# Weights laid out block by block in DRAM, and a ring of six weight blocks instead of five

### Which function is being tuned?

```
q, k, v, u = in_proj(rms_norm(x, g_mix_pre), w_in)            # w_in 1024 x 2560, u = ga * sigmoid(gb)
a = band_attention(q, k, v, bias)                             # 8 heads x 64, 9 chunks of 64 frames
c = silu(group_layer_norm(depthwise_conv(u, w_dw), ...))      # 512 channels, width 31
x = x + rms_norm(concat(rms_norm(a), rms_norm(c)) @ w_out)    # w_out 1024 x 1024
mk, mv = rms_norm(mem) @ wk, rms_norm(mem) @ wv               # 256 memory tokens
x = x + rms_norm(attention(rms_norm(x) @ wq, mk, mv) @ wo)    # 4 heads x 256
x = x + rms_norm(square(relu(rms_norm(x) @ w_up)) @ w_down)   # 1024 -> 4096 -> 1024
```

### Which lines change?

The host lays all weights out in one DRAM tensor, block by block, in the order in which a block lies in SBUF: 128 partitions, and for each of them 4,096 float32 values that follow one another. A block's load from the weights then reads 16 KB in one piece for each partition, where it read eight pieces of 2 KB. The ring has six places instead of five, so the place and the release that each load waits for are worked out anew. The scratch of the dynamic transfers is set to 4,096 bytes instead of 16,384; that leaves the SBUF for the sixth place. Loads of copies, and everything else, stay as they were.

```diff
-NSLOT = 5
+NSLOT = 6
...
+WEIGHTS = (["q", "k", "v", "ga", "gb"] + ["%s%d" % (w, n) for w in ("wout", "wq", "wk", "wv", "wo") for n in range(2)]
+           + ["up%d" % c for c in range(8)] + ["dn%d%d" % (c, half) for c in range(4) for half in range(2)])
...
-    nc = bass.Bass("TRN2", target_bir_lowering=False)
+    nc = bass.Bass("TRN2", target_bir_lowering=False, dynamic_dma_scratch_size=4096)
...
-    w_in = dt_in("w_in", [D, 2560]).ap()
-    w_out = dt_in("w_out", [D, D]).ap()
...
-    wup = dt_in("wup", [D, 4096]).ap()
-    wdn = dt_in("wdn", [4096, D]).ap()
+    wts = dt_in("wts", [len(WEIGHTS), 128, 4096]).ap()
...
-    def kview(w, c0):
-        return w.rearrange("(kc p) c -> p kc c", p=128)[:, :, c0:c0 + 512]
...
     def block_source(w):
-        if w in W_IN:
-            return kview(w_in, W_IN[w])
...
-        return kview(W_SQ[w[:2]], int(w[2]) * 512)
+        return wts[WEIGHTS.index(w)]
...
                     if source_of(g, w) == "copy":
                         load(out=ring[n][:].rearrange("p a b -> p (a b)"), in_=copy_of[w]).then_inc(ring_sem[n], 16)
                     else:
-                        load(out=ring[n][:], in_=block_source(w)).then_inc(ring_sem[n], 16)
+                        load(out=ring[n][:].rearrange("p a b -> p (a b)"), in_=block_source(w)).then_inc(ring_sem[n], 16)
...
+def _blocks(weights):
+
+    tiled = []
+    for w in weights:
+        rows, cols = w.shape
+        b = w.reshape(rows // D, 8, 128, cols // 512, 512).transpose(0, 3, 2, 1, 4)
+        tiled.append(b.reshape(-1, 128, 4096))
+    return np.ascontiguousarray(np.concatenate(tiled, axis=0))
```

More of the change, by code:

```diff
@@ L656, in build @@
     sc = dt_out("sc", [30, 512]).ap()
-    def kview(w, c0):
-        return w.rearrange("(kc p) c -> p kc c", p=128)[:, :, c0:c0 + 512]
-    W_IN = {"q": 0, "k": 512, "v": 1024, "ga": 1536, "gb": 2048}
-    W_SQ = {"wk": wk, "wv": wv, "wq": wq, "wo": wo}
     copies = nc.dram_tensor("copies", [len(SAVED), 128, 4096], BF16, kind="Internal").ap()
@@ L2013 @@
     common = {
-        "mem": f(mem_prompt)[0], "w_in": f(w_in)[0], "w_out": f(w_out)[0], "wq": f(w_mem_q)[0], "wk": f(w_mem_k)[0],
-        "wv": f(w_mem_v)[0], "wo": f(w_mem_o)[0], "wup": f(w_ffn_up)[0], "wdn": f(w_ffn_down)[0],
+        "mem": f(mem_prompt)[0], "wts": _blocks([f(w)[0] for w in (w_in, w_out, w_mem_q, w_mem_k, w_mem_v, w_mem_o, w_ffn_up,
+                                                                  w_ffn_down)]),
         "gfm": np.ascontiguousarray(gfm), "gac": np.ascontiguousarray(gac), "wdw": wdw, "bdw": bdw,
```

### What does the profiler show before the change?

The page is one execution under the profiler, slowest core; times in us unless marked ns, Lnnn a source line. Parts: engine busy times, 40 slices in busy tenths (PEclk is TensorE's granted clock), DMA queues, the critical chain, the costliest instruction groups (busy, mean ns, idle before and its releaser), DMA issues.

```text
span 1230.6 us, 20615 instructions; the slowest of 8 cores (1226.2 to 1230.6 us)
## 1 busy us (share of the span) xinstructions
PE 1055.1 (86%) x6640; PEld 535.8 (44%) x6748; DVE 590.8 (48%) x922; ACT 680.5 (55%) x1519; POOL 100.6 (8%) x152
## 2 busy tenths in 40 slices
PE   3947855666998688999999789998998899999997
PEld 1424633232445434444446344443455444444443
DVE  2352477624455655252439657065547752362214
ACT  3442567445656746644438775454459862457334
POOL 1011000010010000001010001101000000000000
PEclk9967967887998789999999899998999999999999
DMA  9969774196799735557799989999975235348451
GB/s 175 206 79 151 130 163 95 44 169 156 154 177 201 188 104 84 155 90 108 225 207 233 223 201 195 213 259 221 331 242 179 79 112 182 127 140 284 156 172 68
DMA packets 94359, 205.44 MB, mean 167 GB/s; under 512 B 10450, under 2 KB 68736, under 8 KB 83088
## 3 DMA queue, kind: packets, MB, share of 16 engines
q0 software_dynamic: 72032, 148.04, 55.5%
q1 hardware_dynamic: 22224, 56.09, 15.6%
HBM read 211.20 MB, written 49.54 MB: 212 GB/s over the span
## 4 chain that ended last, share of the span: by engine, by line
PE 61%; ACT 11%; DMA 10%; issue 8%; DVE 8%; SPq 1%; ACTq 0%; DVEq 0%; another core or an unknown queue 0%; POOLq 0%
PE p_PB L867 16%; PE p_PB L1117 12%; PE p_PA L867 11%; PE p_PA L873 11%; DMA s_ring<-wup 4%; PE p_PA L1117 2%; PE p_PA L1024 2%; PE p_PA L987 2%; PE p_PT L930 2%; DMA copies<-s_ring 2%; ACT s_P L1272 2%; SPq L1858 1%; DMA s_U<-s_mixT 1%; ACT s_tCB L1405 1%; PE p_PB L873 1%
## 5 line engine op out<-in xcount | busy, mean ns | idle before, releaser
L867 PE MATMUL p_PB<-s_hnB,s_ring 128*128 128x512 bf16 (+1 forms) x1058 | 241.5, 379 | 8.5 <-DMA s_ring<-wup 4.2
L1117 PE MATMUL p_PB<-s_ring,s_hid 128*128 128x512 bf16 x873 | 203.5, 383 | 6.5 <-ACT s_hid L1407 3.4
L867 PEld LDWEIGHTS p_PB<-s_hnB,s_ring 128*128 128x128 bf16 x1088 | 106.4, 99 | 124.8 <-issue 14.8
L867 PE MATMUL p_PA<-s_UV,s_ring 128*128 128x512 bf16 x624 | 144.6, 389 | 3.2 <-DVE s_UV L1492 2.0
L1405 ACT ACTIVATE s_tCB<-p_PB 128x512 f32<-128x512 f32 (+1 forms) x160 | 82.1, 513 | 109.0 <-PE p_PB L867 104.8
L1765 DVE TENSOR_TENSOR s_acc<-s_acc,p_PB 128x512 f32<-128x512 f32 x84 | 56.6, 684 | 167.6 <-PE p_PB L1117 167.1
L1117 PEld LDWEIGHTS p_PB<-s_ring,s_hid 128*128 128x128 bf16 x896 | 86.9, 99 | 107.8 <-issue 10.8
L873 PE MATMUL p_PA<-s_ring,s_mixT 128*128 128x512 bf16 x498 | 117.0, 387 | 4.6 <-DVE s_xt L1746 2.1
L867 PEld LDWEIGHTS p_PA<-s_UV,s_ring 128*128 128x128 bf16 x640 | 63.6, 100 | 80.1 <-issue 14.8
L987 PE MATMUL p_PA<-s_UV,s_KR 128*128 128x256 bf16 x320 | 63.0, 298 | 33.3 <-ACT s_P L1269 17.6
L1407 ACT ACTIVATE s_hid<-s_tCB 128x512 bf16<-128x512 f32 x128 | 80.6, 630 | 12.0 <-ACT s_tCB L1405 0.4
(11 more groups left out here) (245 smaller groups left out, 1417.9 us busy)
## 6 DMA issues: line engine op xcount, KB each, us to landing
s_ring<-copies POOLq DMA_DIRECT2D x60, 1024.0 KB, 7.4
copies<-s_ring POOLq DMA_DIRECT2D x27, 1024.0 KB, 15.2
s_ring<-wup POOLq DMA_DIRECT2D x16, 1024.0 KB, 15.0
s_ring<-wdn POOLq DMA_DIRECT2D x16, 1024.0 KB, 17.6
s_ring<-w_in POOLq DMA_DIRECT2D x10, 1024.0 KB, 18.3
s_xt<-xh SPq DMA_DIRECT2D x16, 512.0 KB, 9.3
y<-s_acc SPq DMA_DIRECT2D x14, 512.0 KB, 5.3
s_gbc<-gpost SPq DMA_DIRECT2D x12, 512.0 KB, 10.8
```

Source lines behind the costliest of these rows:

```text
L867: m = mm(out[:, 0:n], lhsT=w[:, kc, oc * 128:(oc + 1) * 128], rhs=src[:, kc, c0:c0 + n], start=(kc == 0), stop=(kc == 7))
L1117: m = mm(out[0:r, :], lhsT=hidden(g)[:, (8 * c + kc) % 12, ti * 128:ti * 128 + r], rhs=w[:, kc, :], start=(kc == 0 and (c == 0 or not whol ...
```

### How fast was the old version?

| | |
|---|---|
| time, median of 3 runs | 1232.44 us (1229.95 to 1233.76) |
| span of the profiled execution (core 4, the slowest) | 1230.6 us |
| spans of the eight cores | 1226.2 to 1230.6 us |
| TensorE busy | 1055.1 us, 86% |
| ScalarE, VectorE, GpSimd busy | 55%, 48%, 8% |
| mean granted TensorE clock, core 4 | 0.929 |
| DMA | 94,359 packets, 205.44 MB, mean 167 GB/s |

### What was predicted before the run?

The prediction took TensorE, not the weights, to bound the kernel where the change acts. 1232.4 - 4.2 (ring wait) - 1 (s_U and input transfers) = about 1227 us, given as 1228 because the next norm takes part back; range 1217 to 1240.

### Did it help?

Slower: a run takes 4.0% more time than it did.

The changed kernel took 1282.64 us (median, 1279.06 to 1283.82), against 1232.44 us for the kernel before; the ratio is 1.040 (95% interval 1.036 to 1.044). That is 4% slower. The forecast was 1228 us in a range of 1217 to 1240.

What follows compares the result with a forecast made beforehand.

Steps and rivals of the forecast that it cites:

- What bounds the kernel: Where the change acts, TensorE bounds, not the weights; 39.6 us idle behind s_xnb, 14.5 us behind s_U, 4.2 us for weight blocks.
- the stretch of the ring wait: The 4.2 us wait ends a run of pool-queue transfers, a 20.6 us copy and 27.0 us load, where transfers are saturated.
- The step that failed: Transfers into s_U and of inputs share engines with weights that finish sooner; an estimated gain of 1 us more.
- The other side: Larger pieces starve x tiles (10.5 us each) and s_U transfers; doubling costs some 10 us, 1238 us; any slowdown over 0.3%: 0.26.
- The ring: TensorE's one wait of note for weight blocks, 4.2 us on core 4; sixth place or 8 KB rows each enough to hide it.
- the sixth load: The load added in the first burst fills time in which TensorE is not waiting for weights; no cost counted.
- The scratch: The smaller scratch for dynamic transfers should cost nothing, as each load has fewer pieces.

### Why was the prediction wrong?

**What bounds the kernel.** The forecast had TensorE as the bound, with the ring of weight blocks ending only one wait of note, 4.2 us, and far more idle time behind the norms and the s_U transfers. That was right, and it should have decided the question. The transfers that held TensorE up were those of SyncE's queue (the tiles of x and the shifted operand of the convolution, s_U), not the weights. One reading went beyond its rows: that the stretch of the ring wait is saturated is not in the two durations it was read from; the DMA engines' busy share there, 0.95 to 0.97 from 700 to 900 us, shows it.

**The main cause.** In the changed kernel a weight load consists of 16 KB pieces of 0.80 us, where it had 2 KB pieces of 0.12 us. SyncE's transfers share the DMA engines, and in the first stretch they served the two queues in turn, one packet of each: while the first four x tiles landed, 511 of SyncE's packets and 519 of GpSimd's were started. So nearly every 4 KB row of x waited for one 0.80 us piece of a weight. The four tiles took 32.2 us instead of 12.0, TensorE's first projection began at 43.9 us instead of 23.3 us, and the 64 small transfers into s_U landed in 11.7 us (median) instead of 6.1. On the slowest core, that is 28.1 us more wait behind the normalised input and 22.0 us more for s_U, out of 53.0 us of longer span. With the layout alone the kernel took 1.035 times the time before; with the full change 1.040. With six places, the small scratch and the same blocks of 2 MB it took 1.007 times in pieces of 2 KB and 1.018 times in pieces of 8 KB.

**The step that failed.** The forecast counted the longer pieces as a small gain for everyone, an estimated 1 us, because weights would finish sooner and leave the engines to s_U and the inputs. The weights did get cheaper: their queue fell from 56.2% to 49.2% of the engines on the same core. But here the transfers on the path did not gain from the total; they paid for the packets that were served before their own. The sign of this term was wrong, +50 us against -1.

**The other side.** The forecast did name the mechanism as the strongest way to a slower kernel, larger pieces starving the x tiles and s_U, and priced it at some 10 us, by doubling the 10.5 us in which a tile landed, and the s_U transfers. It was left out of the sum, with a chance of 0.26 for any slower kernel. The mechanism held; the price was a fifth of the loss. The four tiles' rows were slowed 2.7 times, which alone moved the first projection by 20.6 us, and s_U and later inputs met long pieces again at about 100, 400, 660 and 720 us, so the lag grew from 23.5 us at the first s_U to 52.1 us by the tile of y that is read back near 720 us. With the first six loads alone in short pieces the kernel still took 1.029 times the time before. A price from rows was to be had: the 5,392 packets of the first 60 us took 64.1% of 16 engines, so a weight piece took about 0.11 us. A piece eight times as long stands before each of 32 rows on each engine. Eight times 0.11 us, less a little for the saved packets, 32 times, gives an estimate of some 25 to 29 us for the first four tiles, where the short pieces took about 4 us.

**The ring.** The forecast counted on 4.2 us from the ring wait, and held either part, the sixth place or the new layout, to be enough. The wait is gone in the full change. With the layout alone the longest wait for the ring was 1.8 us on any core, and with six places and the small scratch, but short pieces, 1.5 us. The gain did not come: that last kernel took 1.001 times the time before (0.998 to 1.004), with the first s_U 6.6 us later on core 0. That the sixth load would fill idle time without a cost was not tested apart from the small scratch.

**The scratch.** The forecast had it as free because each load has fewer pieces. That was right for this change, where all six loads are issued by 4.9 us. With 1,024 pieces to a load the scratch does hold up the issue: with the small scratch alone GpSimd issued three loads and the fourth only at 19.3 us; the time was 1.001 times that before (1.000 to 1.003).

**Open.** Pieces of 2 KB, ordered inside one stretch of 2 MB, still cost some 0.5% over the rows of the matrix. Most of it is there at the first s_U, 4.6 us later on core 0, and the pieces' mean in the first microseconds was 0.157 us against 0.126 us there; why they are slower stays open. So does the cause of the 10.0 us more that TensorE waited for an operand of the attention, s_P.

### What carries over to other kernels?

Before making a bulk transfer's pieces longer, ask which other queue is on the path, and price it: pieces of the other queue on each engine, times the duration of one bulk piece. With the rows' own time added, that gives 32.2 us for the 4 KB rows here, as measured; for the rows of 1 KB into s_U it is too high, as less than one bulk piece was served for each. The gain in bandwidth for the bulk load was worth nothing here, where no one waited for it. Prefetches can stay in short pieces as long as they arrive in time; the price falls on the small, urgent transfers beside them. And when a descriptor scratch is cut, read the issuing engine's first instructions for a gap.

### What did the runs show of the hardware?

- Beside 4 KB rows the DMA engines served the two queues one packet each in turn when the weight pieces were long: 519 to 511 packets with 16 KB pieces, 493 to 511 with 8 KB. The sum of one packet of each, times 32, gave 32.2 and 20.7 us where 32.2 and 20.1 us were measured. With 2 KB pieces it was 650 to 511.
- Beside rows of 1,088 bytes the turns were not equal: 512 rows to 151, 248 and 392 packets of GpSimd's queue that write 8 KB in the changed kernel, and to 1,100, 1,679 and 1,638 that write 1 KB in the kernel before (core 0, the first three groups of s_U transfers).
- A float32 to bfloat16 piece that reads 16 KB took 0.80 us, one of 8 KB 0.43 us and one of 2 KB 0.12 us, in the same stretch of three kernels. Eight short ones would take 0.99 us, so long pieces save about a fifth of the engines' time. The Trainium skill, "DMA: Bandwidth & Descriptors", section "Why small descriptors are slow (HBM only)", puts a fixed cost on each packet; the three durations agree with that in kind, as 16 KB took 6.5 times what 2 KB took, and not eight times.
- With a scratch of 4,096 bytes GpSimd issued three loads of 1,024 pieces and stood still for 14.8 us (core 1, six places) before the fourth; loads of 128 pieces went out six in a row in 3.35 us.
